# Moving the return of expert rows to their tokens into the next expert, with split fp32r products

**Profile.** The page is one execution under the profiler, slowest core; times in us unless marked ns, Lnnn a source line. Parts: engine busy times, 40 slices in busy tenths (PEclk is TensorE's granted clock), DMA queues, the critical chain, the costliest instruction groups (busy, mean ns, idle before and its releaser), DMA issues.

```text
span 1764.9 us, 25254 instructions
## 1 busy us (share of the span) xinstructions
PE 1690.5 (96%) x9586; PEld 1338.5 (76%) x9586; DVE 1348.9 (76%) x1210; ACT 1004.0 (57%) x810; POOL 82.2 (5%) x29
## 2 busy tenths in 40 slices
PE   6997999989999999799999999999999999999997
PEld 6986999978888988677677677677677677676775
DVE  5775555577778595588788798888888888888887
ACT  4563433343333433377677677677676677676776
POOL 0000000013223040000000000000000000000000
PEclk9998999999999999899999999999999999999999
DMA  8452655645334251599999999999999999999993
GB/s 275 140 182 72 191 190 185 194 134 191 103 111 130 84 184 58 214 346 367 328 342 376 328 343 368 327 352 367 329 344 373 326 348 376 318 350 356 342 346 144
DMA packets 234356, 460.34 MB, mean 261 GB/s; under 512 B 7120, under 2 KB 83152, under 8 KB 234192
## 3 DMA queue, kind: packets, MB, share of 16 engines
q1 hardware_dynamic: 234320, 459.85, 74.0%
HBM read 458.77 MB, written 1.05 MB: 261 GB/s over the span
## 4 chain that ended last, share of the span: by engine, by line
PE 59%; issue 34%; POOL 4%; DVE 1%; ACT 1%; DVEq 0%; POOLq 0%; ACTq 0%
PE ps L530 18%; PE ps L531 18%; PE ps L532 18%; POOL arena L1466 4%; PE ps L783 2%; PE ps L797 1%; PE ps L844 1%; ACT split L872 1%; PE ps L706 0%; PE ps L732 0%; DVE arena L1442 0%; PE ps L766 0%; PE ps L720 0%; DVE split L1084 0%; PE ps L580 0%
## 5 line engine op out<-in xcount | busy, mean ns | idle before, releaser
L1084 DVE TENSOR_TENSOR split<-raw,split 128x2048 fp32r<-128x2048 f32 x376 | 869.4, 2314 | 221.4 <-ACT split L872 217.0
L872 ACT CAST split<-raw 128x2048 fp32r<-128x2048 f32 x376 | 717.9, 1910 | 376.9 <-PE ps L532 375.0
L530 PE MATMUL ps<-split,frarena 128*96 128x512 f32 (+2 forms) x1624 | 625.6, 385 | 5.1 <-DVE arena L1262 3.8
L531 PE MATMUL ps<-split,frarena 128*96 128x512 f32 (+2 forms) x1624 | 618.8, 381 | 0.0
L532 PE MATMUL ps<-split,frarena 128*96 128x512 f32 (+2 forms) x1624 | 614.9, 379 | 0.0
L530 PEld LDWEIGHTS ps<-split,frarena 128*96 128x96 f32 (+1 forms) x1624 | 269.8, 166 | 103.5 <-issue 8.5
L532 PEld LDWEIGHTS ps<-split,frarena 128*96 128x96 f32 (+1 forms) x1624 | 269.6, 166 | 98.5
L531 PEld LDWEIGHTS ps<-split,frarena 128*96 128x96 f32 (+1 forms) x1624 | 269.5, 166 | 92.0 <-issue 1.9
L530 PE MATMUL ps<-hT,split 128*128 128x256 f32 x672 | 191.2, 285 | 15.7 <-DVE arena L1262 8.4
L531 PE MATMUL ps<-hT,split 128*128 128x256 f32 x672 | 188.9, 281 | 0.0
L532 PE MATMUL ps<-hT,split 128*128 128x256 f32 x672 | 188.7, 281 | 0.0
(11 more groups left out here) (186 smaller groups left out, 1395.7 us busy)
## 6 DMA issues: line engine op xcount, KB each, us to landing
raw<-in_moe_w_gate SPq DMA_DIRECT2D x98, 1024.0 KB, 5.3
raw<-in_moe_w_up SPq DMA_DIRECT2D x97, 1024.0 KB, 5.7
raw<-in_moe_w_down SPq DMA_DIRECT2D x88, 1024.0 KB, 5.2
raw<-in_w_kv SPq DMA_DIRECT2D x24, 1024.0 KB, 7.7
raw<-in_hgrn_w_in SPq DMA_DIRECT2D x16, 1024.0 KB, 6.9
cst<-in_moe_w_up SPq DMA_DIRECT2D x16, 1024.0 KB, 6.3
cst<-in_moe_w_down SPq DMA_DIRECT2D x16, 1024.0 KB, 5.5
raw<-in_dil_w_q SPq DMA_DIRECT2D x12, 1024.0 KB, 6.5
```

What stands on the lines that cost most here:

```text
L530: mm(out, stationary(0), moving(0), start=start, stop=False, **more)
L531: mm(out, stationary(0), moving(1), start=False, stop=False, **more)
L872: nc.scalar.copy(split[:, SPLIT_OF[n], 0, :], raw_of(n)).then_inc(hi_ready, 1)
L1084: v.tensor_tensor(split[:, s, 1, :], raw_of(n), split[:, s, 0, :].bitcast(F32), ALU.subtract).then_inc(split_ready, 1)
```

**Starting point.**

| | before |
|---|---|
| time, median of 3 runs | 1761.82 us (1761.72 to 1768.94) |
| span of the profiled execution, which is its own time | 1764.9 us |
| TensorE busy (PE) | 1690.5 us, 96% |
| VectorE busy (DVE) | 1348.9 us, 76% |
| ScalarE busy (ACT) | 1004.0 us, 57% |
| DMA engines, share of the span | 74.0% |
| HBM rate over the span | 261 GB/s |
| windows of 60 us within 860 to 1700 us: PE, DVE, ACT busy | 59.6 to 60.0, 48.4 to 53.6, 38.5 to 43.9 us |
| same windows: granted TensorE clock, DMA share | 1.00, 0.92 to 1.00 |

**Reference program.**

```python
def moe_swiglu(h, w_router, w_gate, w_up, w_down):
    t = h.reshape(B * S, Dm)                                  # 256 x 1024
    probs = jax.nn.softmax((t @ w_router).astype(jnp.float32), axis=-1)
    top_p, top_i = lax.top_k(probs, TOP_K)                    # 2 of 8
    top_p = top_p / jnp.sum(top_p, axis=-1, keepdims=True)
    combine = jnp.sum(jax.nn.one_hot(top_i, N_EXPERTS) * top_p[..., None], axis=1)
    out = jnp.zeros_like(t)
    for e in range(N_EXPERTS):                                # D_FF_EXPERT = 3584
        out = out + combine[:, e:e + 1] * swiglu(t, w_gate[e], w_up[e], w_down[e])
    return out.reshape(B, S, Dm)
...
    h = h + moe_swiglu(...)
...
    return rms_norm(h, final_norm)
```

**Change tried.** The placing products of an item move behind the first load's products of the next item (`scatter`, called at j == 0, and once behind the loop). The rows `y` are split in two fp32r parts, `ysplit`, and each 512-column piece is placed by two fp32r products with a 0/1 matrix. The routing weight of each of the 96 slots comes from two more small products in the gather, and multiplies the activation between gate and up. VectorE adds the placed rows in the next item after that item's fourth load is split (j == 1). `ysplit` and `scatterT` are filled with zeros by GpSimd ahead of the first item, which places zeros.

```diff
--- before.py
+++ after.py
@@ -315,14 +315,16 @@
         keymod = take(TT, nj)
         tablef = take(EXTRA + 3)
         gatherP = take(TT, CAP)
-        scatterP = take(TT, CAP)
-        scatterT = take(S)
+        place_weight = take(TT)
+        slot_weight = take(1)
         silu_e = take(512)
         act_e = take(512)
-        ytok = take(D)
         take = carve(frarena)
         xeT = take(2, KT, CAP)
         actT = take(2, 4, CAP)
+        take = carve(hT[:, :, :, :].rearrange("p a b c -> p (a b c)"))
+        scatterT = take(S)
+        ysplit = take(2, D)
 
 
         slot_filled = [sem(f"slot_filled{s}") for s in range(RAWS + MORE_RAWS)]
@@ -373,7 +375,7 @@
         sT_transposed, sT_ready = sem("sT_transposed"), sem("sT_ready")
         silu_done, act_done, act_turned, actT_hi, actT_ready = (sem(n) for n in (
             "silu_done", "act_done", "act_turned", "actT_hi", "actT_ready"))
-        y_half, yt_act, yt_dve = sem("y_half"), sem("yt_act"), sem("yt_dve")
+        y_half, y_hi, y_split, weight_ready = sem("y_half"), sem("y_hi"), sem("y_split"), sem("weight_ready")
         scattered, added = sem("scattered"), [sem(f"added{tt}") for tt in range(TT)]
         normed = sem("normed")
 
@@ -782,8 +784,23 @@
                     for tt in range(TT):
                         last = mm(bank(5 + k // 4)[:, (k % 4) * CAP:(k % 4 + 1) * CAP], hn[:, tt, k * P:(k + 1) * P],
                                   gatherP[:, tt, :], start=(tt == 0), stop=(tt == TT - 1))
+                    if k == 3:
+                        for tt in range(TT):
+                            last = mm(bank(5)[0:CAP, 4 * CAP:4 * CAP + 1], gatherP[:, tt, :], place_weight[:, tt:tt + 1],
+                                      start=(tt == 0), stop=(tt == TT - 1))
                     if k % 4 == 3:
                         last.then_inc(gathered, 1)
+
+            def scatter(before):
+
+                pe.wait_ge(sT_ready, before + 1)
+                pe.wait_ge(y_split, before * 2 + 2)
+                for d in range(2):
+                    for tt in range(TT):
+                        for w in range(2):
+                            last = mm(bank(4 + 2 * tt + d), scatterT[0:CAP, tt * P:(tt + 1) * P],
+                                      ysplit[0:CAP, w, d * 512:(d + 1) * 512], start=(w == 0), stop=(w == 1))
+                        last.then_inc(scattered, 1)
 
             pe.wait_ge(built, 1)
             gather()
@@ -822,11 +839,13 @@
                             if j == PER_ITEM - 1 and d == 0:
                                 last.then_inc(y_half, 1)
                     last.then_inc(weights_used, 1)
-                    if j == 2:
-
-
+                    if j == 0:
+                        scatter(i)
+                    if j == 3:
                         for tt in range(TT):
-                            last = nc.tensor.transpose(bank(7)[0:CAP, tt * P:(tt + 1) * P], scatterP[:, tt, :], ident)
+                            pe.wait_ge(added[tt], i * 2 + 2)
+                        for tt in range(TT):
+                            last = nc.tensor.transpose(bank(7)[0:CAP, tt * P:(tt + 1) * P], gatherP[:, tt, :], ident)
                         last.then_inc(sT_transposed, 1)
                     if kind == "gate" and half == 0 and c > 0:
                         turn_act(c - 1)
@@ -835,14 +854,8 @@
                         pe.wait_ge(built, i + 2)
                         gather()
 
-                pe.wait_ge(sT_ready, i + 1)
-                pe.wait_ge(xe_ready, i * 2 + 4)
-                for d in range(2):
-                    for tt in range(TT):
-                        if tt == 0:
-                            pe.wait_ge((yt_act, yt_dve)[d], i + 1)
-                        mm(bank(4 + 2 * tt + d), scatterT[0:CAP, tt * P:(tt + 1) * P],
-                           ytok[0:CAP, d * 512:(d + 1) * 512], start=True, stop=True).then_inc(scattered, 1)
+            pe.wait_ge(xe_ready, items * 2 + 2)
+            scatter(items)
 
 
         @block.scalar
@@ -1054,11 +1067,15 @@
                     hi(MOE + j + 2, i, PER_ITEM)
                     if j == PER_ITEM - 2:
                         tokens_hi(i + 1)
-                act.wait_ge(y_half, i + 1)
-                nc.scalar.copy(ytok[0:CAP, 0:512], bank(2)[0:CAP, :]).then_inc(yt_act, 1)
+                for d in range(2):
+                    if d == 0:
+                        act.wait_ge(y_half, i + 1)
+                    else:
+                        used(MOE + PER_ITEM - 1, i, PER_ITEM)
+                    nc.scalar.copy(ysplit[0:CAP, 0, d * 512:(d + 1) * 512], bank(2 + d)[0:CAP, :]).then_inc(y_hi, 1)
                 hi(MOE + PER_ITEM + 2, i, PER_ITEM)
             act.preload_act_table_set("natural_log_exp_and_others")
-            inverse_norm(4, [(added[tt], items * 2) for tt in range(TT)], own=Chain(act, act_own_end))
+            inverse_norm(4, [(added[tt], items * 2 + 2) for tt in range(TT)], own=Chain(act, act_own_end))
 
 
         @block.vector
@@ -1362,8 +1379,7 @@
 
                 chain(v.tensor_tensor(gatherP, cc("places").unsqueeze(1).to_broadcast([P, TT, CAP]),
                                       wide(key[:, bass.ds(i, 1), :].rearrange("p x t -> p (x t)"), CAP), ALU.is_equal))
-                v.tensor_tensor(scatterP, gatherP, wide(weight[:, bass.ds(i, 1), :].rearrange("p x t -> p (x t)"), CAP),
-                                ALU.mult).then_inc(built, 1)
+                v.tensor_copy(place_weight, weight[:, bass.ds(i, 1), :].rearrange("p x t -> p (x t)")).then_inc(built, 1)
 
             build(0, own)
             lo(MOE + 2)
@@ -1401,6 +1417,16 @@
                     dve.wait_ge(xe_hi, i * 2 + (q + 1))
                     v.tensor_tensor(xeT[:, 1, 4 * q:4 * q + 4, :], bank(5 + q)[:, 0:4 * CAP].rearrange("p (a b) -> p a b", a=4),
                                     xeT[:, 0, 4 * q:4 * q + 4, :].bitcast(F32), ALU.subtract).then_inc(xe_ready, 1)
+                    if q == 0:
+                        v.tensor_copy(slot_weight[0:CAP, :], bank(5)[0:CAP, 4 * CAP:4 * CAP + 1]).then_inc(weight_ready, 1)
+
+            def add_scattered(i):
+
+                for j in range(4):
+                    half, tt = j // 2, j % 2
+                    dve.wait_ge(scattered, i * 4 + (j + 1))
+                    piece = h[:, tt, half * 512:(half + 1) * 512]
+                    v.tensor_tensor(piece, piece, bank(4 + 2 * tt + half), ALU.add).then_inc(added[tt], 1)
 
             def actT_rest(c, i):
                 dve.wait_ge(actT_hi, i * CHUNKS + (c + 1))
@@ -1426,26 +1452,29 @@
                     if kind == "up" and half == 1:
                         dve.wait_ge(silu_done, i * CHUNKS + (c + 1))
                         used(MOE + j - 1, i, PER_ITEM)
-                        v.tensor_tensor(act_e[0:CAP, :], silu_e[0:CAP, :], bank(1)[0:CAP, :], ALU.mult).then_inc(act_done, 1)
+                        if c == 0:
+                            dve.wait_ge(weight_ready, i + 1)
+                        v.scalar_tensor_tensor(out=act_e[0:CAP, :], in0=silu_e[0:CAP, :], scalar=slot_weight[0:CAP, :],
+                                               in1=bank(1)[0:CAP, :], op0=ALU.mult, op1=ALU.mult).then_inc(act_done, 1)
                     if kind == "gate" and half == 0 and c > 0:
                         actT_rest(c - 1, i)
                     if j == PER_ITEM - 2:
                         actT_rest(CHUNKS - 1, i)
                     lo(MOE + j + 2, i, PER_ITEM)
+                    if j == 1:
+                        add_scattered(i)
                     if j == PER_ITEM - 2:
                         tokens_lo(i + 1)
                     if j == 9:
                         dve.wait_ge(sT_transposed, i + 1)
                         v.tensor_copy(scatterT[0:CAP, :], bank(7)[0:CAP, 0:S]).then_inc(sT_ready, 1)
                         build(i + 1, own)
-                used(MOE + PER_ITEM - 1, i, PER_ITEM)
-                v.tensor_copy(ytok[0:CAP, 512:1024], bank(3)[0:CAP, :]).then_inc(yt_dve, 1)
-                for j in range(4):
-                    half, tt = j // 2, j % 2
-                    dve.wait_ge(scattered, i * 4 + (j + 1))
-                    piece = h[:, tt, half * 512:(half + 1) * 512]
-                    v.tensor_tensor(piece, piece, bank(4 + 2 * tt + half), ALU.add).then_inc(added[tt], 1)
+                for d in range(2):
+                    dve.wait_ge(y_hi, i * 2 + (d + 1))
+                    v.tensor_tensor(ysplit[0:CAP, 1, d * 512:(d + 1) * 512], bank(2 + d)[0:CAP, :],
+                                    ysplit[0:CAP, 0, d * 512:(d + 1) * 512].bitcast(F32), ALU.subtract).then_inc(y_split, 1)
                 lo(MOE + PER_ITEM + 2, i, PER_ITEM)
+            add_scattered(items)
 
 
             dve.wait_ge(gain_in[1], 16 * 3)
@@ -1464,6 +1493,10 @@
                     buf = (kbuf + qbuf)[j]
                     pool.wait_ge(kq_read, g * 6 + (j + 1))
```

(4 more changed lines are left out.)

**After the run.** The edit hardly moved the run time (-0.19%).

| | before | after |
|---|---|---|
| time, median of 20 runs each | 1762.9 us (1760.82 to 1768.94) | 1760.34 us (1755.55 to 1765.27) |
| ratio, with its 95% interval | | 0.9981 [0.9973, 0.9989] |
| span of the profiled execution | 1764.9 us | 1760.9 us |
| its mean granted TensorE clock | 0.986 | 0.981 |

The change makes the kernel 0.19% faster. In a second measurement of both kernels side by side the ratio was 0.9962 [0.9944, 0.9981].

What follows compares the result with a forecast made beforehand. PE's queue between two experts, and then the end, was taken to bound the kernel. Terms of -12.6 (seven boundaries), +3.7 (gathers), +1.85 (zeros) and +3.1 (end) gave -4 us, from 1761.8 to about 1757.8; forecast 1757.5, range 1751 to 1763 us.

Steps and rivals of the forecast that it cites:

- The boundary: Between two experts on PE: 4.14 us of float32 placing become 1.85 of fp32r products plus 0.5 of waiting, saving about 1.8.
- the splits delayed by the additions catch up: Within each expert: four additions (2.7 us) delay later splits, but a load's products take 2.8 us against 2.3 per split.
- The weight products in the gather: In every expert's gather: about four issues at 0.116 us, 0.46 us each, adding 3.7 us over eight.
- the placing of zeros in the first expert: At the first expert, which has no earlier rows to place: adds 1.85 us.
- The end: Behind the last expert: the last split now stands ahead of the additions, the third ending at 1759.4 against 1756.29; 3.1 us lost.
- its -4 us: Whole kernel: the forecast's sum of savings and added costs, from 1761.8 to about 1757.8 us.

**Why the prediction was right on the whole, and which of its steps missed.**

**The main cause.** Returning the rows costs TensorE 2.14 us per expert in place of 4.14, and the weight products and what goes with them cost 0.38, so the period of an expert fell from 126.90 to 125.29 us: 11.3 us in seven periods. About 3.7 us are given back at the two ends of the loop: the first expert places zeros (1.9 us), and the last expert has no next one to hide behind (1.8 us); the first expert's gather adds 0.3. With the same clock at the loop's start that leaves 7.3 us less from the loop's first product to the end. (Two traces in which most of the first load ran at the lower clock have 1026.7 us before and 1019.1 after, 7.6 less, of which 0.4 is two more slow products before.) The measured gain is smaller, 0.19% [0.11, 0.27] or 3.3 us in one measurement and 0.38% [0.19, 0.56] or 6.7 us in another. The second interval holds 7.3 us, the first does not; since the loop's own rows repeat, the rest must lie ahead of the loop or in the clock, and is in part unsettled (below).

**No part gains alone.** With the placing moved behind the next expert's first load but still in float32, the kernel took 1770.46 us, 0.27% more than before: the placing cost 3.44 us, only 0.70 less. With the split and the fp32r products alone, at the old place, it took 1777.58 us, 0.66% more: TensorE waited 2.15 us for the subtraction, and the clock fell behind that wait at five of the seven boundaries, which cost 1.6 us each (periods of 128.99 us against 127.38 where the clock stayed). The passes save 1.30 us for each expert only where their longer preparation is hidden.

**The boundary: mechanism right, size close.** The prediction took off 4.14 us for the float32 placing and put on 1.85 us of fp32r products and 0.5 of waiting for the two subtractions, a saving of 1.8. The placing measured 2.14, of which 0.30 is the wait and the start behind it, so the saving was 2.00 us.

**That the splits delayed by the additions catch up was right.** The four additions end 4.8 us behind the placing (1127.03 + 2.47 = 1129.50, against 1124.73), and no wait of a product for a split shows in the list of TensorE's waits from 870 to 1740 us: the period is accounted for by the placing and the gather to 0.06 us.

**The weight products in the gather were nearly right:** 0.46 us forecast for each expert, 0.33 measured in the gather, and 0.38 in the period when they were taken out. The step that 1.85 us go to the placing of zeros in the first expert held too: 1.86.

**The end was mis-sized.** The prediction counted 3.1 us of loss because VectorE's last split now stands ahead of the additions. The third addition did come 2.7 us later, but in the kernel before the scaling of the final norm had waited behind that very split: from the start of the norm's squares to the first scaling passed 2.94 us before (1756.33 to 1759.27) and 1.81 after (1753.18 to 1754.99). The end lost 1.8 us and not 3.1.

**Altogether** the forecast gained too little at the boundaries (9.4 us net of the weight products in seven experts, where 11.3 were measured) and lost too much at the end. By the loop's own rows its -4 us should have been -7.3. That the measured differences, 3.3 and 6.7 us, lie around 4, and the time of 1760.34 us near the 1757.5 of the forecast, is in part luck: the forecast had no term for the clock, and the clock at the loop's start took 2.3 us back in the trace.

**The clock, left out of the forecast.** Around the routing stage TensorE's granted clock goes to its lower level in every trace. In the first trace of the kernel before it was back at 2.4 GHz ahead of the loop's first product; in both traces of the changed kernel the twelve products of the first load ran 0.43 us apart in place of 0.23, which made the first expert 2.3 us longer, with slower routing products ahead of them. A second trace of the kernel before showed the same, with 14 such products and a first expert 2.7 us longer than in its first, so this varies from one execution to the next. The Trainium skill says so in "TensorE: Matmul & The Clock Gate", section "What's actually happening": the number of products at the lower clock at a start depends on the run; these traces agree, with 0 and 14 products in two executions of one kernel. The Trainium skill's same page, section "Wait — 56ns, not 53.3ns?", gives 426.7 and 215.7 ns from start to start at 512 columns; the traces agree with the first, 0.43 us, and have 0.23 us in place of the second, 7% more, and the measured figure is the one used here. Filling the buffers with zeros by GpSimd alone left the time where it was (1.0000 [0.9985, 1.0014]).

**Ahead of the loop** two executions of one kernel differ by several microseconds too. VectorE's last reciprocal ahead of the routing stage (L1287) starts at 689.12 us in the first trace of the kernel before and at 684.15 in its second; from there to the loop's first product pass 51.92 us with a short stretch of lower clock (13.7 us) and 55.97 with the long one (30.7 us). So the second execution was 5.0 us ahead at that instruction, and the long stretch goes with 4.1 us more from there to the loop and 2.7 in the first expert; the spans were 1764.9 and 1766.8 us.

**What stays open.** The mean clock over the span is 0.9815 and 0.9817 in the runs of the changed kernel against 0.9849, 0.9837 and 0.9843 in those of before. A part of that belongs to the end, where TensorE falls to the lower level behind a wait of 2.81 us for the last subtractions: 10.4 us of lower level within the span against 6.0 in the first traces, 10.2 against 3.6 in the second, which at half the clock in 1761 us are 0.0013 and 0.0019. That is most of the 0.0020 to 0.0026 of the second measurement. What is left would be explained if the long stretch were met more often with the change, which is argued and not shown: all four traces of kernels with the weight products have it, and one of four without. Runs with the same mean clock lie further apart than the medians: in the second measurement the three of the changed kernel at 0.985 took 1756.5 to 1757.2 us, and the five of the kernel before 1763.0 to 1770.2 (this favours the changed kernel somewhat, as more of its lower level lies at its end). With the weight back in the placing matrix and the rest of the change kept, the kernel took 1754.74 us, 0.9934 [0.9911, 0.9957] of before, against 1762.05 for the changed kernel beside it, and its trace had a short stretch (17.1 us); the period explains 3.0 us of this difference and the first load's clock 2.3, and its four runs leave the rest unsettled. That kernel rounds the routing weights to fp32r, and what this does to the values was not measured. Why the stretch is long in one execution and short in another was not settled.

**What to carry to other kernels.**

Splitting a float32 product into fp32r halves shortens TensorE's queue only if the extra rounding and subtraction are hidden; at the old place they turned into a wait and a lower clock. When work moves into the next turn of a loop, count what the first turn does for nothing and what the last turn now does with nothing to hide it: here that took back 3.7 of 11.3 us. To judge changes of 0.2%, read the period of the loop, which repeated to 0.02 us, where whole executions of one kernel spread over 8 to 11 us.

**What the runs showed of the hardware.**

- A float32 product of 512 columns took two records 0.43 us apart at a granted clock of 1.00, an fp32r one 0.23 us: 3.44 us for eight records, with nothing to wait for, against 1.84 for eight fp32r products.
- An idle time of 2.15 us of TensorE between two experts was followed by products at the lower clock at five of seven boundaries (granted clock 0.76 over 7 us), which made the period 128.99 us in place of 127.38; an idle time of 0.40 us there, in the kernel before, left it at 1.00.
- One unchanged kernel had 13.7 us of lower clock around its routing stage in one execution and 30.7 us in another, and with the longer one its routing stage and first expert took 6.8 us more.
- VectorE's multiplication of 96x512 values with a scalar for each partition added took 0.737 us against 0.676 without it; nothing waited for it.
